# Taking the unit-matrix fill matmuls out of a two-model transformer kernel's stage boundaries

### What does this kernel compute?

```python
for l in range(DEPTH):                                    # first block, DEPTH = 1
    z = rms_norm(x, g_mix[l]) @ w_in[l]                   # 1024 x (512+256+1024+2048)
    ...
    x = x + merged @ w_out[l]
    x = x + memory_cross_attention(rms_norm(x, g_cross[l]), rms_norm(mem, g_mem[l]), ...)
    x = x + hierarchical_moe(rms_norm(x, g_moe[l]), ...)
...
def grouped_moe(h, router_w, router_b, w_gate, w_up, w_down):
    ...
    for e in range(N_EXPERTS_2):
        hidden = jax.nn.silu(t @ w_gate[e]) * (t @ w_up[e])
        out = out + combine[:, e:e + 1] * (hidden @ w_down[e]).astype(jnp.float32)
```

### Which lines change?

All ten calls of `keep_warm` and the function itself are taken out. No other line changes.

```diff
-        def keep_warm(n):
-            b = POOLS["B"][turn["B"] % 4]
-            if uses[b]:
-                pe.wait_ge(drained[b], uses[b])
-            for _ in range(n):
-                mm(ps[:, b, :], ident, CST[:, 0:512], True, True)
...
         transposes("mem", ...)
-        keep_warm(4)
         turned("mem", KC)
...
         transposes("x", ...)
-        keep_warm(3)
         turned("x", KC)
...
         out_project("w_out", 2)
-        keep_warm(7)
...
         transposes("xc", ...)
-        keep_warm(2)
         turned("xc", KC)
...
         out_project("co", 1)
-        keep_warm(6)
...
             scatter(1, True)                      # end of moe(L)
-            keep_warm(8 if L == 0 else 16 if L == 1 else 0)
...
             transposes("sbx", ...)
-            keep_warm(4)
             turned("sbx", KC)
...
             out_project("sb_out", 2)
-            keep_warm(16)
...
             transposes("rx", ...)
-            keep_warm(4)
             turned("rx", KC)
...
             out_project("ret_out", 4)
-            keep_warm(14)
```

### What did one profiled run look like?

How to read it: one execution, slowest core, us unless ns; L and a number is a source line. 1 busy time by engine, 2 the same in 40 slices (tenths; PEclk the granted TensorE clock), 3 DMA queues, 4 the chain that set the end, 5 groups by cost and what they waited for, 6 DMA issues and landing times.

```text
span 1748.9 us, 21004 instructions
## 1 busy us (share of the span) xinstructions
PE 1525.9 (87%) x7633; PEld 906.5 (52%) x7634; DVE 666.4 (38%) x1189; ACT 434.1 (25%) x761; POOL 417.4 (24%) x194
## 2 busy tenths in 40 slices
PE   5798978999999979799989999887887699999984
PEld 4676566644433359676434444366766564444331
DVE  3176433421111167454312222458664343222214
ACT  2454432311111133521111111133432312111110
POOL 2595253200000057104000000066662630000000
PEclk9899989999999989799889999988989899999997
DMA  7355942699999948507349999754571166999960
GB/s 254 117 192 182 348 144 97 229 337 394 393 394 395 392 143 310 197 1 265 144 168 395 393 395 395 272 173 166 207 289 56 49 251 250 394 393 394 395 240 36
DMA packets 194774, 447.69 MB, mean 256 GB/s; under 512 B 8812, under 2 KB 10504, under 8 KB 194568
## 3 DMA queue, kind: packets, MB, share of 16 engines
q1 hardware_dynamic: 187072, 438.96, 68.0%
q0 software_dynamic: 1440, 6.29, 1.0%
q10 hardware_dynamic: 6184, 1.36, 0.4%
HBM read 445.55 MB, written 1.05 MB: 255 GB/s over the span
## 4 chain that ended last, share of the span: by engine, by line
PE 45%; issue 20%; DVE 16%; DMA 9%; SPq 5%; ACT 2%; POOL 2%; ACTq 1%; DVEq 0%; POOLq 0%
PE ps L364 42%; SPq L955 5%; DVE AROW L1451 3%; DMA ring_lo<-in_ada_w 2%; DMA ring_hi<-in_w_up 1%; DMA ring_lo<-in_w_up 1%; DMA ring_hi<-in_moe_w_up 1%; DMA ring_lo<-in_moe_w_up 1%; DVE ST L1337 1%; POOL WLO L1937 1%; PE ps L374 1%; DVE HTL L1387 1%; ACT WHI L1052 1%; PE ps L679 1%; ACTq L1089 1%
## 5 line engine op out<-in xcount | busy, mean ns | idle before, releaser
L1937 POOL TENSOR_TENSOR WLO<-ring_lo,WHI 128x1024 fp32r<-128x1024 f32 (+1 forms) x160 | 395.3, 2492 | 327.1 <-ACT WHI L1052 326.8
L364 PE MATMUL ps<-ring_hi,Z 128*64 128x512 f32 x1248 | 284.4, 605 | 14.4 <-DMA ring_hi<-in_moe_w_up 5.1
L364 PE MATMUL ps<-ring_lo,Z 128*64 128x512 f32 x1152 | 259.7, 600 | 11.0 <-issue 4.1
L1915 POOL TENSOR_TENSOR RS<-MS,NEGH 128x2 f32<-128x2 f32 (+1 forms) x19 | 16.2, 851 | 968.4 <-DVE MS L1347 667.4
L1052 ACT ACTIVATE WHI<-ring_lo 128x1024 fp32r<-128x1024 f32 (+1 forms) x160 | 164.2, 1046 | 314.0 <-PE ps L364 237.6
L364 PE MATMUL ps<-WHI,HTH 128*128 128x512 f32 (+1 forms) x512 | 205.6, 402 | 37.5 <-POOL WLO L1937 32.6
L364 PE MATMUL ps<-WLO,HTH 128*128 128x512 f32 (+1 forms) x512 | 203.1, 397 | 0.0
L364 PE MATMUL ps<-WHI,HTL 128*128 128x512 f32 (+1 forms) x512 | 202.6, 396 | 0.0
L364 PEld LDWEIGHTS ps<-ring_hi,Z 128*64 128x64 f32 x1248 | 91.9, 139 | 184.7 <-issue 174.5
L364 PEld LDWEIGHTS ps<-ring_lo,Z 128*64 128x64 f32 x1152 | 82.3, 138 | 166.7 <-issue 153.3
L1687 DVE TENSOR_TENSOR Z<-ps,Z 64x512 f32<-64x512 f32 x50 | 34.7, 694 | 343.5 <-ACT Z L1186 343.5
(11 more groups left out here) (237 smaller groups left out, 1689.7 us busy)
## 6 DMA issues: line engine op xcount, KB each, us to landing
ring_lo<-in_ada_w SPq DMA_DIRECT2D x24, 2048.0 KB, 8.2
ring_lo<-in_moe_w_gate SPq DMA_DIRECT2D x16, 2048.0 KB, 14.6
ring_lo<-in_moe_w_up SPq DMA_DIRECT2D x16, 2048.0 KB, 19.5
ring_lo<-in_moe_w_down SPq DMA_DIRECT2D x16, 2048.0 KB, 18.5
ring_hi<-in_moe_w_gate SPq DMA_DIRECT2D x16, 2048.0 KB, 15.8
ring_hi<-in_moe_w_up SPq DMA_DIRECT2D x16, 2048.0 KB, 20.6
ring_hi<-in_moe_w_down SPq DMA_DIRECT2D x16, 2048.0 KB, 19.2
ring_lo<-in_ret_w_in SPq DMA_DIRECT2D x12, 2048.0 KB, 9.7
```

The source lines that it names most:

```text
L364: return nc.tensor.matmul(o, l, r, start=start, stop=stop, skip_group_check=True)
L1937: nc.gpsimd.tensor_tensor(WLO[:, q, 0:size], slot(r)[:, q * size:(q + 1) * size], WHI[:, q, 0:size].bitcast(F32), ALU.subtract).then_inc(S ...
```

### How fast was the old version?

| | before |
|---|---|
| time, median of 3 runs | 1754.79 us (1748.9 to 1761.05) |
| profiled execution: its time / its span | 1750.77 us / 1748.9 us |
| TensorE matmul busy | 1525.9 us, 87% of the span |
| VectorE / ScalarE / GpSimd busy | 666.4 / 434.1 / 417.4 us |
| mean granted TensorE clock | 0.941 |
| unit-matrix fills (84 matmuls, 168 records) | 81.1 us busy |
| DMA | 447.69 MB, mean 256 GB/s |

### Did it help?

The edit cost 0.64% of the run time.

| | before | after |
|---|---|---|
| median of 13 runs each | 1755.76 us | 1765.35 us |
| lowest / highest run | 1748.83 / 1762.27 us | 1759.98 / 1774.88 us |
| span of the profiled execution | 1748.9 us | 1766.9 us |
| mean granted clock in it | 0.941 | 0.913 |
| TensorE matmul busy | 1525.9 us | 1470.2 us |

The change made the kernel slower: the ratio after/before is 1.0064, 95% interval 1.0046 to 1.0082. TensorE has 84 matmuls less, yet it was busy for only 55.7 us less than before, not for 81.1 us, since more of its real work ran at half clock. The two profiled executions lie 18.0 us apart, more than the medians (9.6 us), because the one of before (1750.77 us) is faster than its median and the one of after (1768.78 us) slower than its own. A difference between two single traces is therefore read here only where the same rows explain it.

A forecast was written before the change was run, and what follows sets the result against it. At stage boundaries TensorE waits for VectorE, and fills only hold its clock; cold starts cost 13 us at experts, 8 us at projections, about 1 us at the query: 22 us, less 4 us, giving 1773 us, range 1757 to 1788 us.

The forecast's parts named there:

- the fills stand inside TensorE's waits: At stage boundaries TensorE waits for VectorE; removing 81 us of fills brings each next stage only some tenths of a microsecond forward.
- sixteen transposes behind an idle engine take 1.7 us more: Transposes at a stage's start: 1.97 us after a fill and 2.44 us of idling, 3.68 us after 4.47 us of idling.
- each expert stage pays 4.4 us, 13 us in all: Three mixtures of experts: each pays 1.7 us for cold transposes and 2.7 us for a cold start of real matmuls.
- a late expert stage reaches the end: Expert stage's start: DMA share is only 0.58, as next loads wait for the first expert's matmuls, so delay reaches the end.
- The step that failed: Input projections of x, stick-breaking and retention layers: cold starts of 2.7 us each, 8 us; cross-attention query about 1 us.
- the 22 us: Whole kernel: cold-start cost of the three expert stages, three input projections and cross-attention query, before 4 us is taken off.
- 4 us for tenths gained and hidden cold time: Whole kernel: 4 us off the 22 us for tenths gained and cold time that weight splitting and VectorE hide.

The follow-up runs named there:

- the turns late: Kernel before, retention layer's modulation rows 22 and 23 turned behind all projections: 1746.78 us with all fills, 1757.23 us with none, 1759.35 us without those ahead of the experts.

### Why was the prediction right in its direction and too high in its sum?

The main cause of the measured 9.6 us (1755.76 to 1765.35 us) is cold clock at the start of the three mixtures of experts. Without fills TensorE idles for 6 to 14 us there, and its granted clock falls from full speed (2.4 GHz) to half of it (1.2 GHz): in the third stage's transposes it was 1.00 before and 0.50 after. From the first transpose to the first reload of weights the three stages took 3.7, 0.6 and 5.6 us longer in the trace, 9.9 us. Over nine traces the same three starts sum to 88.5 to 92.1 us with these fills and to 96.1 to 99.0 us without them or with them cut short. The means are 7 us apart, so by these traces about 7 us of the 9.6 us stand there, and the rest is not placed. Put back alone, the three fills ahead of these stages gave 1758.1 us, the time of the kernel before within its interval. In a kernel where TensorE takes the last two rows of VectorE's modulation dots (the sums of products that VectorE makes for the retention layer) behind the projections, taking out these three alone cost 12.6 us (1746.78 to 1759.35 us), and taking out the other eight as well cost nothing more (1757.23 us). In the traces of that pair, though, the expert starts differ by only 4.2 us of 13.3 us, and 3.1 us stand ahead of the first fill taken out, where both kernels are the same.

- The prediction said that the fills stand inside TensorE's waits and that taking 81 us of them away brings almost nothing forward. That held: at the retention layer the projection starts 16.4 us after the first transpose with and without its fill.
- It said that sixteen transposes behind an idle engine take 1.7 us more. They took 3.68 us, not 1.97 us, in the third expert stage, and behind fills that ended 4.6 us ahead of them they still took 3.67 us.
- It said that each expert stage pays 4.4 us, 13 us in all. The traces of before and after have 9.9 us, and the mean over all traces is 7 us: 3.6 us in the first stage, 0.5 us in the second and 3 us in the third, whose start in the kernel before (28.7 us) was a short one (32 us in two other traces with its fill). In the second stage there was little to lose: even with its fill of 16 matmuls its first expert's matmuls ran partly cold in the profiled execution of the kernel before (9.51 us, against 8.78 us without and 7.09 us warm). Putting the fills back or taking them out moved the medians by 7 to 13 us in two of three pairs of kernels, and not at all in the third.
- It said that a late expert stage reaches the end, since the reloads wait for the first expert. That held: from the first reload of the third stage to the last one, 225 us both times.
- **The step that failed** is the term "the input projections of x, of the stick-breaking layer and of the retention layer pay 2.7 us each, 8 us, and the cross-attention query about 1 us". With all eight fills outside the experts out the kernel was 1.9 us slower than before (1758.1 against 1756.16 us) in one pair and 2.1 us faster (1757.23 against 1759.35 us) in the other, and with three of them alone put back it still took 1768.71 us, 1.0084 times the kernel before. Those cold starts exist (eight matmuls in 3.5 us at the retention layer, some 1.7 us lost against 0.23 us apiece warm), but no loss of theirs shows in the medians. In the traces of before and after, the stretches with these projections did grow, by 2.7 us up to the first expert stage, 3.8 us in the stick-breaking layer and 2.2 us in the retention layer. With all eight of these fills in and only the experts' out they grew as much (3.1, 2.5 and 2.7 us, with the turns late), so the growth can't be put down to them. What moves these stretches stays open.
- Of the 22 us, less 4 us for tenths gained and hidden cold time, 9 us are left when that term goes, near the 9.6 us measured. Part of this nearness is luck, as the three experts' terms were 4.4 us each and the stages paid 0.5 to 3.6 us in the mean. The prediction held a change of over 1% for likelier than one within it (53% to 43%), and the measured one is 0.64%.

One kernel doesn't fit by sums: without the three fills ahead of the experts, but with the others, it took 1755.86 us, as the kernel before. Its trace has the cold expert stages and a wait of 1.25 us, not 7.7 us, for VectorE's dots in the retention layer. With that wait taken away, the same removal cost 12.6 us. That fits a cost hidden by the shorter wait, but it isn't shown: the trace of this kernel is 10.8 us longer than that of before, with 9.7 us more in the expert starts, 11.1 us more in the stick-breaking layer and 9.0 us less in the retention layer. So either group of fills alone kept the time of the kernel before, and only with the wait taken away did the experts' fills show as the ones that count. The trace of the kernel with only the experts' fills has the short wait too (1.15 us), so its parity may hold some hidden cost of the other eight; that kernel with the wait taken away was not run. The kernel with the experts' fills cut short took 1774.75 us. Of the 10.2 us that its trace has over the one without fills, 6.3 us stand in the stick-breaking layer, where TensorE waits 6.34 us for a split whose weights could load only after VectorE's slow dots; why it came there is open.

The spread of the runs goes with the clock as well: in the 13 runs of the kernel after, the fastest (1759.98 us) had a mean clock of 0.919 and the slowest (1774.88 us) one of 0.910. Which of the two leads the other no run here shows. The Trainium skill, "TensorE: Matmul & The Clock Gate", Part 1 (The HAM clock gate), says that the gate has two levels, 1.2 and 2.4 GHz, and that it looks at activity in free-running windows, so that the same kernel gets another number of cold matmuls from run to run; the spread from 0.910 to 0.919 agrees with it, though cold matmuls were not counted run by run.

### What carries over to other kernels?

A fill of an idle engine is worth what the next critical stretch gains in clock, and only if it ends close enough ahead of it. Here transposes that began 2.44 us behind a fill ran warm (1.97 us), and those that began 4.6 us behind one ran cold (3.67 us). A short gap is no guarantee, as the retention layer's transposes show below. Three fills ahead of the experts did the work of eleven (1758.1 us). Price a cold start by the stage behind it: where the loads of a bandwidth-bound stream wait for the first results, it goes through to the end; ahead of the dense projections here it could not be measured. When taking something out costs nothing, look in the trace for a wait that became shorter before calling it free. And before a difference of some microseconds is put down to a change, compare stretches that the change doesn't touch: here the stick-breaking layer took 203.9 us in one trace and 215.0 us in another, of two kernels that are the same in it up to its output projection.

### What did the runs show of the hardware?

- Seven multiply-adds of 128x512 on VectorE took 7.69 us with GpSimd mostly idle, and 17.45 us while GpSimd split weights. Keeping TensorE from waiting for such dots made the kernel faster (1756.62 to 1746.78 us, ratio 0.9954); all fills together are worth a ratio of 1.0064.
- A fill of 16 matmuls (13.9 us) ahead of a stage doesn't ensure full clock in it: the second expert stage ran its transposes warm (1.97 us) behind such a fill, but its first expert's 32 gate and up matmuls took 9.51 us, against 7.09 us warm. The first stage has like waits of about 1 us in it and stayed warm there (7.09 us), so the runs don't show what decides it.
- A short gap behind a fill doesn't ensure it either: in the kernel before, the retention layer's sixteen transposes began 2.12 us behind 14.0 us of fill at a granted clock of 1.00 and took 3.05 us at a mean clock of 0.61. Those of the third expert stage began 2.44 us behind their fill and took 1.97 us at 1.00.
